# Differential attention: score maps on row halves of TensorE in two sets of PSUM banks, and the combined map turned through one bank

## Chip, cores and metric

One core of one Trainium2 chip runs the kernel. The metric is the device time of one execution in microseconds (us); lower is better. TensorE, VectorE, ScalarE, GpSimd and SyncE are written PE, DVE, ACT, POOL and SP in the profile.

## The reference, cut to what matters

One layer over 512 latent tokens (and 256 context tokens that serve as further keys): a token mixer (a Fourier group and six heads of differential attention), then a routed mixture of experts. The change is in the attention alone:

```python
def diff_attn_block(q, k, v, lam):
    s = jnp.einsum("bqhmd,bkhmd->bhmqk", q, k).astype(jnp.float32) * (DIFF_HEAD_DIM ** -0.5)
    p = jax.nn.softmax(s, axis=-1)
    a = p[:, :, 0] - lam * p[:, :, 1]
    return jnp.einsum("bhqk,bkhe->bqhe", a.astype(v.dtype), v)
```

Each head has two score maps (index m), each over 64 channels. Their softmaxes are combined with a learned factor, the combined map is multiplied by the values (128 wide), and the result is RMS-normalised per token and head. All data are float32.

## The kernel before, in words

All weights and tokens pass once: modulation vectors, the input projection (line 817), the Fourier group (lines 837 and 846), attention, modulation 4 and 5 (line 765), the output projection (line 940), routing, the experts (lines 1063 to 1092, over half of the span) and the final sum. The order of each engine's work is written out by hand, with semaphores between the engines; engines take their instructions in order.

Attention works in 24 **units**: 6 heads times 4 blocks of 128 queries, each against 768 keys. Unit n is called by `pe_unit`, `act_unit`, `dve_unit` and `pool_unit`; the first head is written out, the other five run in a hardware loop over h. A unit passes through these steps:

- POOL `stage_q` (line 1554): copies the unit's 128 query columns twice, once with the upper and once with the lower 64 partitions set to zero, so that a matmul over all 128 partitions gives one map.
- PE `scores` (lines 857 and 858): for each map m one matmul of 512 and one of 256 columns. The stationary operand is the zeroed copy, the moving one is the head's keys. Map 0 lies in PSUM banks 0 and 1, map 1 in banks 2 and 3. There is one set of them, so scores of map m of the next unit wait for this unit's exponential of map m (`exped[m]`).
- DVE (line 1233): the negated row maximum of each map, 128x768 from PSUM.
- ACT `exps` (line 596): the exponential of each map with its row sum, PSUM to SBUF (`prob`, two slots).
- DVE: reciprocals of the two sums (line 1240), the factor (line 1241) and the combination over 768 columns (line 1242), SBUF to SBUF. The DVE waits here for both exponentials of the same unit before it goes on to the next unit's maxima.
- PE `turn_probs` (line 875): six 128x128 transposes of the combined map into banks 4 and 5, two units later. ACT copies the first four out (line 601), DVE the last two (line 1225), into `aT`.
- PE `values` (line 866): six matmuls that accumulate in bank 6, three units later. ACT scales and copies the result out (line 606) and squares it with a sum (line 608).
- POOL `o_rms_` (lines 1561, 1564, 1566): mean, power of -1/2 and scaling of the result.
- PE `turn_out_rows` (line 882): one transpose into bank 7, four units later; ACT copies it to `mixT` (line 612).

On PE the order in a unit is scores of map 0, turn (n-2), scores of map 1, values (n-3), turn of the output (n-4). A float32 matmul leaves two records in the trace (two passes), a transpose one. After the loop PE finishes the last three units and runs modulation 4 and 5, which wait for the last output's copies.

Of the kernel before, what the change touches and what calls it, by code (L numbers as in the profile page):

```python
# [10 lines left out]
ALU = mybir.AluOpType  # L11
# [3 lines left out]
P = 128  # L15
# [8 lines left out]
VD = 2 * HD  # L24
# [49 lines left out]
def build(nc, A):  # L74
# [3 lines left out]
    with ctx:  # L78
# [89 lines left out]
        qz = freg[:, 0:512].rearrange("p (s m n) -> p s m n", s=2, m=2)  # L168
# [33 lines left out]
        q_staged = sem("q_staged")  # L202
        s_done = [sem("s_done0"), sem("s_done1")]
        nmax = [sem("nmax0"), sem("nmax1")]
        exped = [sem("exped0"), sem("exped1")]
        combined, at_done = sem("combined"), sem("at_done")
# [115 lines left out]
        turn_bank, half_bank, sum_bank = (0, 1, 2, 6), (3, 3, 0, 1), (4, 5, 7, 6)  # L322

# [218 lines left out]
        def _(act):  # L542
# [56 lines left out]
            def at_evac(n, qt):  # L599
                act.wait_ge(at_done, n + 1)  # L600
                act.activation(aT[:, qt % 2, 0:512], ps[:, 4], ACT.Copy).then_inc(at_out[0], 1)

            def square(n, qt):
                act.wait_ge(pv_done, n + 1)
                act.wait_ge(combined, n + 1)
                act.activation(osb[:, qt % 2], ps[:, 6, 0:VD], ACT.Copy, scale=stat[:, qt, 4:5]).then_inc(o_copied, 1)
                act.wait_ge(o_copied, n + 1)
                act.activation(junk, osb[:, qt % 2], ACT.Square, accum_out=stat[:, qt, 7:8]).then_inc(o_square, 1)

            def ot_evac(n, h, qt):  # L610
                act.wait_ge(ot_done, n + 1)
                act.activation(mixT[:, at((2 + h) * NLAT + qt * P, P)], ps[:, 7, 0:P], ACT.Copy,
                               scale=gsub[:, 1:2]).then_inc(ot_out, 1)

            def act_unit(h, u):
                n = h * NT + u
                first = isinstance(h, int) and h == 0
                if not first or u >= 2:
                    at_evac(n - 2, (u - 2) % 4)
                exps(n, h, u)  # L620
                if not first or u >= 3:
                    square(n - 3, (u - 3) % 4)
                if not first:
                    ot_evac(n - 4, h - 1, u)

            act.wait_ge(setup, 1)
            for u in range(NT):
                act_unit(0, u)
            with act.Fori(1, HEADS) as h:
                for u in range(NT):  # L630
                    act_unit(h, u)
            at_evac(UNITS - 2, 2)
            square(UNITS - 3, 1)
            ot_evac(UNITS - 4, HEADS - 1, 0)
            at_evac(UNITS - 1, 3)
            square(UNITS - 2, 2)
            ot_evac(UNITS - 3, HEADS - 1, 1)
            square(UNITS - 1, 3)
            ot_evac(UNITS - 2, HEADS - 1, 2)
            ot_evac(UNITS - 1, HEADS - 1, 3)  # L640
# [111 lines left out]
        def _(pe):  # L752
# [100 lines left out]
            def scores(n, h, qt, m):  # L853
                if m == 0:
                    pe.wait_ge(q_staged, n + 1)
                need(pe, exped[m], n)
# [4 lines left out]
            def values(n, h, qt):  # L861
                pe.wait_ge(at_out[0], n + 1)
                pe.wait_ge(at_out[1], n + 1)
                need(pe, o_copied, n)
                for k in range(NCT + NT):
                    last = mm(ps[:, 6, 0:VD], aT[:, qt % 2, k * P:(k + 1) * P], vt[:, k, at(h * VD, VD)],
                              start=(k == 0), stop=(k == NCT + NT - 1))
                last.then_inc(pv_done, 1)

            def turn_probs(n, qt):  # L870
                pe.wait_ge(combined, n + 1)
                need(pe, at_out[0], n)
                need(pe, at_out[1], n)
                for k in range(NCT + NT):
                    last = nc.tensor.transpose(psf[:, 2048 + k * P:2048 + (k + 1) * P],
                                               prob[:, qt % 2, 0, k * P:(k + 1) * P], ident)
                last.then_inc(at_done, 1)

            def turn_out_rows(n, qt):
                pe.wait_ge(o_normed, n + 1)  # L880
                need(pe, ot_out, n)
                nc.tensor.transpose(ps[:, 7, 0:P], onrm[:, qt % 2], ident).then_inc(ot_done, 1)

            def pe_unit(h, u):
                n = h * NT + u
                first = isinstance(h, int) and h == 0
                scores(n, h, u, 0)
                if not first or u >= 2:
                    turn_probs(n - 2, (u - 2) % 4)
                scores(n, h, u, 1)  # L890
                if not first or u >= 3:
                    values(n - 3, h - (1 if u < 3 else 0), (u - 3) % 4)
                if not first:
                    turn_out_rows(n - 4, u)
# [3 lines left out]
            for u in range(NT):  # L898
                pe_unit(0, u)
            with pe.Fori(1, HEADS) as h:  # L900
                for u in range(NT):
                    pe_unit(h, u)
            turn_probs(UNITS - 2, 2)
            values(UNITS - 3, HEADS - 1, 1)
            turn_out_rows(UNITS - 4, 0)
            turn_probs(UNITS - 1, 3)
            values(UNITS - 2, HEADS - 1, 2)
            turn_out_rows(UNITS - 3, 1)
            values(UNITS - 1, HEADS - 1, 3)
            turn_out_rows(UNITS - 2, 2)  # L910
            turn_out_rows(UNITS - 1, 3)
# [225 lines left out]
        def _(dve):  # L1137
# [77 lines left out]
            N_LINK = 2  # L1215

            def alink(ins, n, k):
                ins.then_inc(dve_step, 1)
                dve.wait_ge(dve_step, att0 + k + 1 + n * N_LINK)

            att0 = steps[0]

            def at_evac(n, qt):
                dve.wait_ge(at_done, n + 1)
                dve.tensor_copy(aT[:, qt % 2, 512:768], ps[:, 5, 0:256]).then_inc(at_out[1], 1)

            def dve_unit(h, u):
                n = h * NT + u
                first = isinstance(h, int) and h == 0
                st = stat[:, u]  # L1230
                for m in range(2):
                    dve.wait_ge(s_done[m], n + 1)
                    dve.tensor_reduce(st[:, m:m + 1], psf[:, 1024 * m:1024 * m + NTOK], AX, ALU.max, negate=True)\  # L1233
                       .then_inc(nmax[m], 1)
                    if m == 0 and (not first or u >= 2):
                        at_evac(n - 2, (u - 2) % 4)

                dve.wait_ge(exped[0], n + 1)
                dve.wait_ge(exped[1], n + 1)
                alink(dve.reciprocal(st[:, 4:6], st[:, 2:4]), n, 0)  # L1240
                alink(dve.scalar_tensor_tensor(st[:, 6:7], st[:, 2:3], lam[:, 4:5], st[:, 5:6], ALU.mult, ALU.mult), n, 1)
                dve.scalar_tensor_tensor(prob[:, u % 2, 0], prob[:, u % 2, 1], st[:, 6:7], prob[:, u % 2, 0],
                                         ALU.mult, ALU.add).then_inc(combined, 1)

            dve.wait_ge(setup, 1)
            for u in range(NT):
                dve_unit(0, u)
            with dve.Fori(1, HEADS) as h:
                for u in range(NT):
                    dve_unit(h, u)  # L1250
            steps[0] += N_LINK * UNITS
            at_evac(UNITS - 2, 2)
            at_evac(UNITS - 1, 3)
# [275 lines left out]
        def _(pool):  # L1529
# [22 lines left out]
            def stage_q(n, h, qt):  # L1552
                need(pool, s_done[1], n - 1)
                pool.tensor_tensor(qz[:, qt % 2], qT[:, at(h * NLAT + qt * P, P)].unsqueeze(1).broadcast_to([P, 2, P]),
                                   const[:, C_MAP:C_MAP + 2].unsqueeze(2).broadcast_to([P, 2, P]), ALU.mult)\
                    .then_inc(q_staged, 1)
# [179 lines left out]
```

## Time and profile before

| | us |
|---|---|
| median of 3 runs (lowest, highest) | 1182.46 (1181.05, 1183.55) |
| the profiled execution | 1181.87 |
| its span, first to last instruction | 1180.0 |
| mean granted TensorE clock | 0.969 of full |
| first row maximum of the attention to the last unit's (line 1233) | 262.09 to 369.54 |
| start of modulation 4 behind the attention (line 765) | 382.63 |

The profile is of one execution. Times in rows are microseconds from the start of the span. A matmul's record reaches beyond its streaming, so consecutive matmuls overlap in the list: the time that one costs PE is the distance from its start to the next start. A row "xN" merges N neighbouring instructions. In brackets stands how long the engine was idle before, and which instruction ended that.

### The profile page before, as it was taken

The numbers are of one execution on the slowest core, as the hardware profiler recorded it, in microseconds if no ns is written. First come the engines' busy times: TensorE is split into PE (matmuls) and PEld (weight loads), VectorE is DVE, ScalarE is ACT, GpSimd is POOL, SyncE is SP. The second block draws the span as 40 slices with busy tenths as digits, with TensorE's granted clock in tenths as the row PEclk, the third lists the DMA queues.
The fourth block names the chain that finished last, engine by engine and source line by source line (L and its number), as shares of the span: only waits on it lengthen the run. The fifth ranks groups of instructions, "written<-read, shape, count | busy, mean of one in ns | idle before, by whom it ended". The sixth has DMA issues, their size and how long they took to land.

```text
span 1180.0 us, 21472 instructions
## 1 busy us (share of the span) xinstructions
PE 1078.1 (91%) x6192; PEld 570.4 (48%) x6193; DVE 380.2 (32%) x966; ACT 270.8 (23%) x676; POOL 426.7 (36%) x476
## 2 busy tenths in 40 slices
PE   3799999989998998779999989999899989899865
PEld 3344444446776444445555544554455545455322
DVE  4211101017775133822322222232222222222365
ACT  3100010116776022011222211221122112122420
POOL 2011100003545031555555544555455545455200
PEclk9899999999999998979999989999999999999987
DMA  9931011054000501497998998999999999997295
GB/s 347 384 129 72 1 71 72 21 214 193 0 0 0 215 36 71 182 407 305 400 405 353 396 411 319 396 409 410 396 385 409 408 393 365 410 405 290 75 384 190
DMA packets 82605, 304.74 MB, mean 258 GB/s; under 512 B 16920, under 2 KB 17488, under 8 KB 65936
## 3 DMA queue, kind: packets, MB, share of 16 engines
q1 hardware_dynamic: 60272, 267.82, 57.8%
q0 software_dynamic: 17984, 33.63, 7.7%
q10 hardware_dynamic: 4320, 2.91, 0.9%
q8 instruction: 17, 0.28, 0.1%
q14 instruction: 12, 0.10, 0.0%
HBM read 293.76 MB, written 30.43 MB: 275 GB/s over the span
## 4 chain that ended last, share of the span: by engine, by line
PE 62%; DMA 14%; DVE 9%; issue 7%; SPq 6%; ACT 1%; POOL 0%; DVEq 0%; POOLq 0%; ACTq 0%
PE ps L1063 23%; PE ps L817 15%; PE ps L1092 11%; DMA hreg<-in_w_up 6%; PE ps L940 5%; DVE stat L1233 4%; DMA heap<-y_rows 3%; DMA heap<-in_w_mod 2%; SPq L459 2%; DMA heap<-in_w_up 2%; PE ps L765 2%; PE ps L1081 2%; SPq L463 1%; PE ps L846 1%; SPq L469 1%
## 5 line engine op out<-in xcount | busy, mean ns | idle before, releaser
L1063 PE MATMUL ps<-heap,sreg 128*64 128x256 f32 x2560 | 314.2, 389 | 17.5 <-DMA heap<-in_w_up 9.9
L1063 PEld LDWEIGHTS ps<-heap,sreg 128*64 128x64 f32 x2560 | 180.3, 139 | 147.8 <-issue 68.6
L1634 POOL DMA_INDIRECT hreg<-h_rows,take x168 | 170.3, 1014 | 59.2 <-issue 54.3
L1092 PE MATMUL ps<-heap,sreg 128*64 128x512 f32 x800 | 190.0, 596 | 0.5 <-ACT sreg L695 0.5
L817 PE MATMUL ps<-heap,hreg 128*128 128x512 f32 x416 | 183.9, 597 | 2.2 <-DVE hreg L1192 2.2
L1652 POOL DMA_INDIRECT y_rows<-freg,put x100 | 103.7, 1037 | 226.1 <-issue 219.4
L1463 DVE TENSOR_TENSOR sreg<-ps,heap 128x128 f32<-128x128 f32 x100 | 29.2, 292 | 421.7 <-ACT heap L708 421.7
L817 PEld LDWEIGHTS ps<-heap,hreg 128*128 128x128 f32 x416 | 77.9, 191 | 93.2 <-issue 91.9
L700 ACT ACTIVATE freg<-ps 128x512 f32<-128x512 f32 x100 | 59.7, 597 | 149.2 <-PE ps L1092 149.2
L1092 PEld LDWEIGHTS ps<-heap,sreg 128*64 128x64 f32 x800 | 57.6, 137 | 72.4 <-issue 58.1
L1454 DVE STREAM_TRANSPOSE sreg<-hreg 128x512 f32<-128x512 f32 x81 | 90.0, 1111 | 7.9 <-DMA hreg<-h_rows,take 7.1
L1063 PE MATMUL ps<-hreg,sreg 128*64 128x256 f32 x640 | 80.3, 395 | 10.7 <-DMA hreg<-in_w_up 10.7
L379 POOL TENSOR_TENSOR sreg<-sreg 128x256 f32<-128x256 f32 (+1 forms) x16 | 15.9, 994 | 160.8 <-DVE sreg L370 160.8
L708 ACT ACTIVATE heap<-ps 128x128 f32<-128x128 f32 x100 | 27.8, 278 | 172.3 <-PE ps L1063 172.3
L1063 PEld LDWEIGHTS ps<-hreg,sreg 128*64 128x64 f32 x640 | 45.9, 141 | 43.4 <-issue 23.9
L695 ACT ACTIVATE sreg<-ps 128x128 f32<-128x128 f32 x100 | 27.8, 278 | 168.2 <-PE ps L1081 168.2
L940 PE MATMUL ps<-heap,hreg 128*128 128x512 f32 x128 | 55.4, 593 | 0.0
L857 PE MATMUL ps<-heap,freg 128*128 (+1 forms) x96 | 49.5, 597 | 5.2 <-ACT sreg L596 3.8
L596 ACT ACTIVATE sreg<-ps,stat 128x768 f32<-128x768 f32 x48 | 43.3, 901 | 28.2 <-DVE stat L1233 27.9
L1233 DVE TENSOR_REDUCE stat<-ps 128x1 f32<-128x768 f32 x48 | 45.7, 954 | 2.0 <-PE ps L858 2.0
L358 DVE TENSOR_TENSOR sreg<-ps,freg 128x256 f32<-128x256 f32 (+1 forms) x16 | 8.9, 558 | 116.0 <-PE ps L817 116.0
L1634 POOL DMA_INDIRECT sreg<-h_rows,take x40 | 40.5, 1012 | 14.9 <-issue 14.9
(255 smaller groups left out, 964.6 us busy)
## 6 DMA issues: line engine op xcount, KB each, us to landing
heap<-in_w_down SPq DMA_DIRECT2D x63, 1024.0 KB, 14.6
heap<-in_w_gate SPq DMA_DIRECT2D x43, 1024.0 KB, 9.5
heap<-in_w_up SPq DMA_DIRECT2D x43, 1024.0 KB, 12.2
heap<-in_w_mod SPq DMA_DIRECT2D x12, 2048.0 KB, 12.3
hreg<-in_w_gate SPq DMA_DIRECT2D x20, 1024.0 KB
hreg<-in_w_up SPq DMA_DIRECT2D x20, 1024.0 KB
heap<-in_w_in SPq DMA_DIRECT2D x5, 2048.0 KB, 20.7
heap<-y_rows SPq DMA_DIRECT2D x5, 2048.0 KB, 11.2
```

Source lines behind the costliest of these rows:

```text
L596: act.activation(prob[:, qt % 2, m], psf[:, 1024 * m:1024 * m + NTOK], ACT.Exp, bias=stat[:, qt, m:m + 1], accum_out=stat[:, qt, 2 + m:3 + ...
L700: act.activation(yb[:, u], ybank(turnbuf(u)), ACT.Copy).then_inc(y_ready, 1)
L817: last = mm(ps[:, i % 4], hT[:, k, t * P:(t + 1) * P], w[:, k], start=(k == 0), stop=(k == KC - 1))
L857: mm(ps[:, 2 * m], qz[:, qt % 2, m], kT[:, at(h * NTOK, 512)], start=True, stop=True)
L940: last = mm(ps[:, 2 * (t % 2) + n], mixTv[:, c, t * P:(t + 1) * P], w[n][:, c], start=(c == 0), stop=(c == MIXC - 1))
L1063: last = mm(pair(turnbuf(u))[64 * f:64 * f + 64], xgT[:, turnbuf(u), k], gu[:, :, k, P * f:P * f + P], start=(k == 0), stop=(k == KC - 1))
L1092: last = mm(ybank(turnbuf(u - 1))[64 * n:64 * n + 64], m[:, c], dn[:, c, n * 512:(n + 1) * 512], start=(c == 0), stop=(c == 1))
L1233: dve.tensor_reduce(st[:, m:m + 1], psf[:, 1024 * m:1024 * m + NTOK], AX, ALU.max, negate=True)\
L1454: dve.transpose(xgT[:, s].rearrange("p c (a j) -> p a c j", a=2), xg(u).rearrange("p (a i c) -> p a c i", a=2, c=KC)).then_inc(xt_ready, 1)
L1463: dve.tensor_tensor(hmid[:, turnbuf(u)], pair(turnbuf(u))[:, 1], usil[:, turnbuf(u)], ALU.mult).then_inc(mid_ready, 1)
L1634: pool.indirect_dma_start(xg(u % U)[:, s * 256:s * 256 + 256], None, h2_dram.rearrange("r (q n) -> (r q) n", q=4), bass.IndirectOffsetOnAx ...
L1652: pool.indirect_dma_start(y_dram.rearrange("r (f n) -> (r f) n", f=2), bass.IndirectOffsetOnAxis(put[:, (u - 1) % U, 0:1], 0), yb[:, (u - ...
```

## The change

- The zeroed query copies and POOL's `stage_q` go. A map's scores take the 64 partitions of its own channels (`r`), so the two maps sit on the two row halves of PE's array. Scores of a unit are four matmuls: map 0 on 512 keys, map 1 on 256, map 1 on 512, map 0 on 256. A unit's two maps lie end to end in three banks (0 to 2 or 3 to 5), and units alternate between the two sets. Since the middle bank is shared, PE waits for its own second matmul (`s_part`) before the fourth, and one semaphore each (`s_done`, `nmax`, `exped`) stands for both maps.
- The combined map is turned through bank 6 alone: four transposes, which ACT copies out, then, behind the values of the unit before, two more, which DVE copies out. Values and the turned output share bank 7.
- The combination is split: DVE takes columns 0 to 511, POOL columns 512 to 767, as a product and a sum.
- DVE does reciprocals and combination of unit n-1 between the two row maxima of unit n; the output's copy (`out_evac`) moves from ACT to DVE; the turn of the output comes six units later in place of four.
- The hardware loops become written-out code.

```diff
+        def scores_of(n, m):
+            k = 1536 * (n % 2) + NTOK * m
+            return psf[:, k:k + NTOK]
...
-            def exps(n, h, qt):
-                need(act, at_done, n - 1)
+            def exps(n):
+                need(act, at_done[1], n - 1)
+                act.wait_ge(nmax, n + 1)
                 for m in range(2):
-                    act.wait_ge(nmax[m], n + 1)
-                    act.activation(prob[:, qt % 2, m], psf[:, 1024 * m:1024 * m + NTOK], ACT.Exp,
-                                   bias=stat[:, qt, m:m + 1], accum_out=stat[:, qt, 2 + m:3 + m]).then_inc(exped[m], 1)
+                    last = act.activation(prob[:, n % 2, m], scores_of(n, m), ACT.Exp, bias=stat[:, n % NT, m:m + 1],
+                                          accum_out=stat[:, n % NT, 2 + m:3 + m])
+                last.then_inc(exped, 1)
...
+            for n in range(UNITS + 3):
+                if n >= 3:
+                    out_copy(n - 3)
+                if n < UNITS:
+                    exps(n)
+                if 1 <= n <= UNITS:
+                    low_evac(n - 1)
+                if n >= 3:
+                    square(n - 3)
...
-                mm(ps[:, 2 * m], qz[:, qt % 2, m], kT[:, at(h * NTOK, 512)], start=True, stop=True)
-                mm(ps[:, 2 * m + 1, 0:256], qz[:, qt % 2, m], kT[:, at(h * NTOK + 512, 256)],
-                   start=True, stop=True).then_inc(s_done[m], 1)
+            def scores(n):
+                h, qt = n // NT, n % NT
+                need(pe, exped, n - 1)
+                for m, k0, width in ((0, 0, 512), (1, 0, 256), (1, 256, 512), (0, 512, 256)):
+                    r = slice(64 * m, 64 * m + 64)
+                    if (m, k0) == (0, 512):
+                        pe.wait_ge(s_part, n + 1)
+                    last = mm(scores_of(n, m)[:, k0:k0 + width], qT[r, h * NLAT + qt * P:h * NLAT + qt * P + P],
+                              kT[r, h * NTOK + k0:h * NTOK + k0 + width], start=True, stop=True)
+                    if (m, k0) == (1, 0):
+                        last.then_inc(s_part, 1)
+                last.then_inc(s_done, 1)
+
+            def turn_probs(n, high):
+                if high:
+                    pe.wait_ge(at_out[0], n + 1)
+                else:
+                    need(pe, at_out[1], n)
+                pe.wait_ge(combined[high], n + 1)
+                for k in range(4, 6) if high else range(4):
+                    last = nc.tensor.transpose(ps[:, 6, k % 4 * P:k % 4 * P + P], prob[:, n % 2, 0, k * P:(k + 1) * P], ident)
+                last.then_inc(at_done[high], 1)
...
+            for n in range(UNITS + 6):
+                if n < UNITS:
+                    scores(n)
+                if n >= 6:
+                    turn_out_rows(n - 6, min(n - 3, UNITS))
+                if 2 <= n < UNITS + 2:
+                    turn_probs(n - 2, 0)
+                if 3 <= n < UNITS + 3:
+                    values(n - 3, n - 5)
+                if 2 <= n < UNITS + 2:
+                    turn_probs(n - 2, 1)
...
+            def combine_low(n):
+                dve.wait_ge(recips, n + 1)
+                p0, p1 = (prob[:, n % 2, m, 0:512] for m in range(2))
+                dve.scalar_tensor_tensor(p0, p1, stat[:, n % NT, 6:7], p0, ALU.mult, ALU.add).then_inc(combined[0], 1)
...
+            for n in range(UNITS + 6):
+                if n >= 6:
+                    out_evac(n - 6)
+                if n < UNITS:
+                    row_max(n, 0)
+                if 1 <= n <= UNITS:
+                    reciprocals(n - 1)
+                    combine_low(n - 1)
+                if n < UNITS:
+                    row_max(n, 1)
+                if 2 <= n < UNITS + 2:
+                    high_evac(n - 2)
...
+            def combine_high(n):
+                pool.wait_ge(recips, n + 1)
+                p0, p1 = (prob[:, n % 2, m, 512:768] for m in range(2))
+                link(pool.tensor_scalar(p1, p1, stat[:, n % NT, 6:7], None, ALU.mult))
+                pool.tensor_tensor(p0, p0, p1, ALU.add).then_inc(combined[1], 1)
...
+            for n in range(UNITS + 3):
+                if n < UNITS:
+                    combine_high(n)
+                if n >= 3:
+                    o_rms_(n - 3)
```

## Rows read from the trace of the kernel before

**Rows 1.** Stretch: us, busy PE, PEld, DVE, ACT, POOL, then clock, DMA share, GB/s

```profile
330.00:350.00 20.00, 20.00 (x114) 14.99 (x114) 14.48 (x27) 15.22 (x42) 9.08 (x16) 1.00 0.00 0
```

**Rows 2.** Timeline of PE, one unit: start, length, instruction

```profile
325.13 1.02 PE L857 MATMUL ps<-heap,freg 128*128 x2
...
326.42 0.82 PE L875 MATMUL ps<-const,sreg 128*128 128x128 f32 x6
327.08 1.02 PE L857 MATMUL ps<-heap,freg 128*128 x2
...
328.37 1.50 PE L866 MATMUL ps<-heap,freg 128*128 x12
329.71 0.27 PE L882 MATMUL ps<-const,freg 128*128 128x128 f32 x1
329.82 0.59 PE L857 MATMUL ps<-heap,freg 128*128 x1
```

**Rows 3.** Timeline of DVE, the same unit

```profile
325.97 0.17 DVE L1240 RECIPROCAL stat<-stat 128x2 f32<-128x2 f32 x1 [1.13 <-ACT sreg L596]
...
326.43 1.02 DVE L1242 SCALAR_TENSOR_TENSOR sreg<-sreg,stat 128x768 f32<-128x768 f32 x1
327.37 0.95 DVE L1233 TENSOR_REDUCE stat<-ps 128x1 f32<-128x768 f32 x1
328.23 0.41 DVE L1225 COPY freg<-ps 128x256 f32<-128x256 f32 x1
328.57 0.96 DVE L1233 TENSOR_REDUCE stat<-ps 128x1 f32<-128x768 f32 x1
```

**Rows 4.** Timeline of ACT, the same unit

```profile
324.88 0.90 ACT L596 ACTIVATE sreg<-ps,stat 128x768 f32<-128x768 f32 x1 [0.23 <-DVE stat L1233]
...
329.56 0.90 ACT L596 ACTIVATE sreg<-ps,stat 128x768 f32<-128x768 f32 x1 [0.22 <-DVE stat L1233]
```

**Rows 5.** Timeline of PE where matmuls use parts of the array

```profile
251.96 7.11 PE L765 MATMUL ps<-heap,grow 128*32 128x256 f32 x128
...
569.28 0.33 PE L1081 MATMUL ps<-const,sreg 128*128 128x128 f32 x1
569.54 1.95 PE L1063 MATMUL ps<-heap,sreg 128*64 128x256 f32 x16
```

**Rows 6.** Timeline of all engines, first units of the attention

```profile
262.09 0.96 DVE L1233 TENSOR_REDUCE stat<-ps 128x1 f32<-128x768 f32 x1 [1.77 <-PE ps L858]
...
267.74 0.90 ACT L596 ACTIVATE sreg<-ps,stat 128x768 f32<-128x768 f32 x1 [2.48 <-DVE stat L1233]
...
269.72 0.17 DVE L1240 RECIPROCAL stat<-stat 128x2 f32<-128x2 f32 x1 [1.15 <-ACT sreg L596]
```

**Rows 7.** Groups of DVE by shape: count, busy us, mean ns, idle before

```profile
L1242 DVE SCALAR_TENSOR_TENSOR sreg<-sreg,stat 128x768 f32<-128x768 f32 x24 | 24.4, 1018 | 0.8
L1519 DVE SCALAR_TENSOR_TENSOR heap<-heap,wkf 128x512 f32<-128x512 f32 x24 | 18.0, 752 | 11.4 <-DMA heap<-y_rows 10.8
```

**Rows 8.** Groups of POOL by shape: count, busy us, mean ns, idle before

```profile
L1561 POOL TENSOR_SCALAR stat<-stat 128x1 f32<-128x1 f32 x24 | 16.1, 669 | 55.2 <-ACT freg L608 55.2
L1614 POOL TENSOR_SCALAR heap<-const,heap 128x128 f16<-128x128 f32 x8 | 10.4, 1313 | 7.1 <-DVE heap L1384 7.1
L379 POOL TENSOR_TENSOR sreg<-sreg 128x256 f32<-128x256 f32 x8 | 5.8, 725 | 97.1 <-DVE sreg L370 97.1
```

**Rows 9.** Timeline of POOL, the unit of rows 2

```profile
326.76 0.74 POOL L1561 TENSOR_SCALAR stat<-stat 128x1 f32<-128x1 f32 x1 [2.27 <-ACT freg L608]
...
328.21 0.40 POOL L1566 TENSOR_TENSOR freg<-grow,stat 128x128 f32<-128x128 f32 x1
```

**Rows 10.** Timeline of all engines, end of the attention

```profile
369.54 0.95 DVE L1233 TENSOR_REDUCE stat<-ps 128x1 f32<-128x768 f32 x1
...
381.01 0.19 POOL L1561 TENSOR_SCALAR stat<-stat 128x1 f32<-128x1 f32 x1 [0.82 <-ACT freg L608]
...
382.63 1.65 PE L765 MATMUL ps<-heap,grow 128*32 128x256 f32 x16
```

More of the change, by code:

```diff
@@ L604, in square, with out_copy @@
+            def out_copy(n):
                 act.wait_ge(pv_done, n + 1)
[L605 to L606 removed]
+                act.wait_ge(recips, n + 1)
+                need(act, o_normed, n - 1)
+                act.activation(osb[:, n % 2], ps[:, 7, 0:VD], ACT.Copy, scale=stat[:, n % NT, 4:5]).then_inc(o_copied, 1)
+            def square(n):
                 act.wait_ge(o_copied, n + 1)
[L608 removed]
@@ L610, in ot_evac @@
[L610 to L624, printed above, removed]
@@ L626, in _ @@
-            act.wait_ge(setup, 1)
[L627 to L639, printed above, removed]
@@ L850, in _, with values @@
                 modulation(m)
[L853 to L856, printed above, removed]
-                mm(ps[:, 2 * m], qz[:, qt % 2, m], kT[:, at(h * NTOK, 512)], start=True, stop=True)
-                mm(ps[:, 2 * m + 1, 0:256], qz[:, qt % 2, m], kT[:, at(h * NTOK + 512, 256)],
-                   start=True, stop=True).then_inc(s_done[m], 1)
-            def values(n, h, qt):
+            def scores(n):
[19 more added lines that the diff above has]
+                last.then_inc(at_done[high], 1)
+            def values(n, turned):
+                h = n // NT
                 pe.wait_ge(at_out[0], n + 1)
@@ L864, in values @@
                 need(pe, o_copied, n)
+                need(pe, ot_out, turned)
                 for k in range(NCT + NT):
-                    last = mm(ps[:, 6, 0:VD], aT[:, qt % 2, k * P:(k + 1) * P], vt[:, k, at(h * VD, VD)],
+                    last = mm(ps[:, 7, 0:VD], aT[:, n % 2, k * P:(k + 1) * P], vt[:, k, h * VD:h * VD + VD],
                               start=(k == 0), stop=(k == NCT + NT - 1))
                 last.then_inc(pv_done, 1)
[L870 to L877, printed above, removed]
@@ L879, in turn_out_rows @@
-            def turn_out_rows(n, qt):
+            def turn_out_rows(n, copied_):
                 pe.wait_ge(o_normed, n + 1)
+                pe.wait_ge(o_copied, copied_)
                 need(pe, ot_out, n)
[L882 to L894, printed above, removed]
+                nc.tensor.transpose(ps[:, 7, 256:256 + P], onrm[:, n % 2], ident).then_inc(ot_done, 1)
@@ L896, in _ @@
             pe.wait_ge(fmix_ready, 2)
             pe.wait_ge(mod_ready, 5)
[L898 to L908, printed above, removed]
@@ L1212, in _ @@
                 modulation_out(m)
[L1215 to L1243, printed above, removed]
@@ L1245, in _, with high_evac @@
-            dve.wait_ge(setup, 1)
[L1246 to L1253, printed above, removed]
+            def high_evac(n):
+                dve.wait_ge(at_done[1], n + 1)
+                need(dve, pv_done, n - 1)
+                dve.tensor_copy(aT[:, n % 2, 512:768], ps[:, 6, 0:256]).then_inc(at_out[1], 1)
@@ new lines, in out_evac, with row_max @@
+            def out_evac(n):
+                dve.wait_ge(ot_done, n + 1)
+                c = (2 + n // NT) * NLAT + n % NT * P
+                dve.tensor_scalar(mixT[:, c:c + P], ps[:, 7, 256:256 + P], gsub[:, 1:2], None, ALU.mult).then_inc(ot_out, 1)
+            def row_max(n, m):
+                dve.wait_ge(s_done, n + 1)
+                last = dve.tensor_reduce(stat[:, n % NT, m:m + 1], scores_of(n, m), AX, ALU.max, negate=True)
+                if m:
+                    last.then_inc(nmax, 1)
@@ new lines, in reciprocals @@
+            def reciprocals(n):
+                st = stat[:, n % NT]
+                dve.wait_ge(exped, n + 1)
+                link(dve.reciprocal(st[:, 4:6], st[:, 2:4]))
+                dve.scalar_tensor_tensor(st[:, 6:7], st[:, 2:3], lam[:, 4:5], st[:, 5:6], ALU.mult, ALU.mult).then_inc(recips, 1)
+            def combine_low(n):
+                dve.wait_ge(recips, n + 1)
+                p0, p1 = (prob[:, n % 2, m, 0:512] for m in range(2))
+                dve.scalar_tensor_tensor(p0, p1, stat[:, n % NT, 6:7], p0, ALU.mult, ALU.add).then_inc(combined[0], 1)
@@ L1567, in o_rms_ @@
                     .then_inc(o_normed, 1)
-            att0 = steps[0]
-            pool.wait_ge(g_done, NT)
-            pool.wait_ge(turn_out, sum(1 for x in plan_proj["pe"] if x))
-            stage_q(0, 0, 0)
-            def pool_unit(h, u, last=False):
-                n = h * NT + u
-                first = isinstance(h, int) and h == 0
-                if not last:
-                    stage_q(n + 1, h + (1 if u == NT - 1 else 0), (u + 1) % NT)
-                if not first or u >= 3:
-                    o_rms_(n - 3, (u - 3) % 4)
@@ L1582, in _ @@
-            for u in range(NT):
-                pool_unit(0, u)
-            with pool.Fori(1, HEADS - 1) as h:
-                for u in range(NT):
-                    pool_unit(h, u)
-            for u in range(NT):
-                pool_unit(HEADS - 1, u, last=(u == NT - 1))
-            o_rms_(UNITS - 3, 1)
-            o_rms_(UNITS - 2, 2)
-            o_rms_(UNITS - 1, 3)
-            steps[0] += UNITS
-            pool.wait_ge(s_done[1], UNITS)
+            for n in range(UNITS + 3):
[3 more added lines that the diff above has]
+                    o_rms_(n - 3)
```

43 lines of the change are left out of this document (17 added, 26 removed).

## The prediction

> **What bounds the kernel now.** I read the stretches first, to find the attention's steady part, then the chain of waits inside it, then the timeline of each engine over one unit. The stretch view shows PE busy for all of 20 us, with VectorE at 14.5, ScalarE at 15.2 and GpSimd at 9.1 us, the full clock and no transfers [rows 1]. The chain of waits names VectorE's maxima and ScalarE's exponentials there, and no matmul; so two candidates have to be held apart, and the timelines do it.
>
> PE's unit runs from 325.13 to 329.82, which is 4.69 us [rows 2]. Its pieces by distance of starts: scores of a map 1.29, turn 0.66, scores of the other map 1.29, values 1.34, output turn 0.11; together 4.69. Nothing is left over: PE is streaming all the time, so it cannot run a unit faster than this with these instructions.
>
> VectorE and ScalarE close a loop of their own [rows 3, 4]: second maximum to its exponential 328.57 to 329.56, 0.99; exponential to reciprocal 324.88 to 325.97, 1.09; reciprocal to combination 0.46; combination to first maximum 0.94; to the copy 0.86; to the second maximum 0.34. The sum is 4.68. No matmul ends any of these waits. **Two bounds thus lie within 0.01 us of each other**, and a change gains only if it shortens both. This one touches both.
>
> Over the stage: the first maximum starts at 262.09 [rows 6], the last unit's at 369.54 [rows 10], 107.45 us for 23 distances (4.67 each), and then 13.09 us to the start of modulation 4 at 382.63.
>
> **PE after the change.** Scores keep their columns, but each map uses 64 of the array's rows. If both halves stream at once, each carries 768 columns, so a unit's scores cost 1.29 in place of 2.58 us. The trace has no matmuls on row halves. Its nearest rows are column tiles: 128 records of 256 columns, four column groups at a time, take 7.11 us, 0.056 each, where one such pass alone costs 1.29/6 = 0.215 [rows 2, 5]; that is 3.9 of 4 ways. The bounds are therefore 1.29 (both halves) and 2.58 (no overlap; below 1.29 the column count excludes a gain). I take 1.29, by the nearest row. The four matmuls are ordered so that each half gets 512 and 256 columns; the wait for the second one falls while the first, twice as long, still streams, so it costs nothing with overlap, and only the fourth matmul and what follows stand behind it. Changing between tiled and full use is priced by the experts' turn: 569.28 to 569.54 is 0.26 us, of which 0.11 is streaming, so 0.15 [rows 2, 5]; once per unit it stays below 0.3 even if paid both ways. The other matmuls and transposes keep their counts. Sum: 1.29 + 0.15 + 0.66 + 1.34 + 0.11 = 3.55 us.
>
> **VectorE and ScalarE after it.** Exponentials now wait for both maxima (the maps share a bank), run back to back, and the reciprocals of unit n-1 follow the first maximum of unit n. The loop is: second maximum to exponential 0.99 [rows 3, 4]; the pair of exponentials to the reciprocals 267.74 to 269.72, 1.98 [rows 6]; reciprocal to combination 0.46 [rows 3]; combination of 512 columns, then the next second maximum. That combination is priced by the row of the same shape, 752 ns against 1018 for 768 [rows 7], 0.27 less, so 0.94 - 0.27 = 0.67 to the next start. Sum: 0.99 + 1.98 + 0.46 + 0.67 = 4.10 us. The first maximum (0.86), the copy of two turned blocks (0.34) and the output's copy (at most 0.34, half that copy's columns) together take 1.54, and lie beside the 1.98 of the exponentials. ScalarE's own sum falls, since the output's copy leaves it.
>
> PE's 3.55 leaves 0.55 us of each 4.10. That pays for the round trip of bank 6: four transposes, ScalarE's copy, two transposes, VectorE's copy. The values of the unit before (1.34) lie between the two groups of transposes. ScalarE's copy waits in its queue behind both exponentials, and PE's second group waits for it, with the next scores queued behind that; two sets of banks let those scores be a unit ahead of the maxima, so a few tenths there are covered. If the cover were gone, scores would come late by what is over, and the output's copy and first maximum of the next unit with them.
>
> **GpSimd.** `stage_q` goes (a 128x256 operation per unit), two operations of 256 columns come. The sum is bounded by the 725 ns of a 128x256 addition [rows 8]. The product has no row; the nearest are 0.19 us for one column [rows 10] and 1.31 for 128 columns with a float16 result [rows 8], that is 0.2 to 2.6 for 256. I take 0.6, as it reads one operand fewer than the addition, which is nearest in shape and type. With the normalisation (326.76 to 328.61, less 0.55 of blocked time as below, 1.3 [rows 9]) GpSimd needs 0.6 + 0.73 + 1.3 = 2.6 and may wait 0.75 for the port: 3.4 of 4.10 us. It is hidden, and the turn of the high part comes most of a unit later.
>
> The waiting is seen in rows: GpSimd's one-column operation takes 0.74 us where it starts inside VectorE's combination, and 0.19 where VectorE is idle [rows 3, 9, 10]. The split halves start on the same event, so GpSimd's runs behind VectorE's and not beside it. The Trainium skill ("SBUF — State Buffer", section "Who interferes with whom") says that a VectorE instruction with two SBUF inputs and a GpSimd one that reads SBUF exclude each other, and that the first to issue holds the port; the row agrees for the order that it shows, and the opposite order is a rival below.
>
> **The sum.** 23 distances of 4.10 are 94.3 us in place of 107.45: 13.1 less. The tail gets longer: the last unit has both exponentials behind its second maximum (1.98 in place of 1.09) where one lay beside it before, and I add this 0.9: 13.1 - 0.9 = 12.2 us. What follows (modulation, output projection, experts) starts earlier by as much; transfers were at zero in the stretch [rows 1], so none is late. 1181.87 - 12.2 = 1169.7 against the profiled execution, which lies 0.59 under the median shown; on the median 1170.3.
>
> **The rivals.**
> 1. *Half an overlap.* If the two passes of a matmul hold back the next matmul's start, the halves overlap only in part: a pass of 512 columns costs 2 x 0.215 = 0.43, and starts in order leave four of these end to end, 1.72 us, with the short ones beside them. PE then needs 3.98, and with the handovers I estimate 4.18 a unit: 23 x 0.08 = 1.8 more, 1172. The Trainium skill ("TensorE: Matmul & The Clock Gate", Part 3) has matmuls start and end in program order. The 3.9 of 4 ways of the column groups speak against it mattering here [rows 5].
> 2. *No overlap on row halves, slower.* PE's unit becomes 2.58 + 0.15 + 0.66 + 1.34 + 0.11 = 4.84 and binds: 23 x 4.84 = 111.3, 3.9 more than now; with the tail's 0.9 and bank 6's round trip, which then adds to a full PE, some 6 in all: 1188. It decides as soon as scores cost over 2.4 us. For it: no row shows such halves. Against it: column groups do overlap.
> 3. *GpSimd takes the port first.* If its product precedes VectorE's combination, that loop grows by 0.6 to 4.7 us, and the gain is gone: 23 x 0.03 and the tail's 0.9 more than now, 1184. Against it: VectorE waits for its own preceding instruction, the shortest handover there is.
> 4. *GpSimd's product at its upper bound*, 2.6 us: GpSimd needs 5.4 a unit and binds; 23 x 0.73 = 17 and the tail's 0.9 more than now, 1200.
> 5. *Another handover eats part of it*, a unit at 4.4, 23 x 0.3 = 6.9 above the forecast: 1177.
>
> **Chances.** Forecast 0.58, half an overlap 0.13, no overlap 0.09, port 0.07, GpSimd's product 0.05, other handover 0.08. About 0.2% (2.4 us) is what a measurement can tell from no change. Faster: 0.58 + 0.13 + 0.08 and a part of the port case, 0.80; the same 0.05; slower 0.15. The range takes in the forecast with 0.15 us a unit to either side (3.5 us), rival 1 and rival 5 with some 2 beyond it: 1166 to 1179.
>
> **What would show it.** Right: in the changed profile, the starts of the two maps' first passes within some hundredths of a microsecond; maxima 4.1 us apart; gaps of about half a microsecond on PE per unit; VectorE's idle time in front of the reciprocal, ended by ScalarE; the 512-column combination at 0.75. Wrong: scores of map 1 starting where map 0 ends, combinations longer than 0.8, idle time in front of the transposes ended by GpSimd, or a PE without gaps at over 4.5 us a unit.

## The result, and the profile after

The changed kernel takes 1177.89 us (median of 10 runs, 1174.13 to 1179.54) against 1183.62 for the kernel before on the same chip: a ratio of 0.9952, 95% interval 0.9933 to 0.9971. That is 5.7 us faster, where the prediction had 12.2. In a second set of runs it gave 1178.23 against 1184.59, 0.9949 (0.9928 to 0.9970). The sign was right, the size was less than half.

The view by stretch, the counterpart of [rows 1]: us, busy PE, weight loads, DVE, ACT, POOL, then clock, DMA share, GB/s.

```profile
330.00:350.00 20.00, 19.60 (x126) 13.99 (x124) 16.10 (x34) 13.01 (x37) 15.24 (x22) 1.00 0.01 1
```

PE is still busy for nearly all of the time, although each map's scores now stream on half the array. ScalarE is freer (13.0 in place of 15.2 us), and GpSimd fuller (15.2 in place of 9.1). The groups of the attention's stretch by shape: count, busy us, mean ns, idle before and what ended it.

```profile
L848 PE MATMUL ps<-heap 64*128 64x512 f32 x96 | 39.0, 643 | 3.7 <-ACT sreg L599 2.4 <-DVE modc L1161 1.4
L1538 POOL TENSOR_SCALAR sreg<-sreg,stat 128x256 f32<-128x256 f32 x24 | 35.6, 1484 | 94.9 <-DVE stat L1217 94.9
L1222 DVE SCALAR_TENSOR_TENSOR sreg<-sreg,stat 128x512 f32<-128x512 f32 x24 | 18.0, 752 | 0.8
L1539 POOL TENSOR_TENSOR sreg<-sreg 128x256 f32<-128x256 f32 x24 | 17.4, 725 | 2.0
L1205 DVE TENSOR_SCALAR hreg<-ps,gsub 128x128 f32<-128x128 f32 x24 | 8.4, 351 | 20.4 <-PE ps L879 20.4
```

The combination of 512 columns costs 0.752 us and GpSimd's addition 0.725, both as forecast from [rows 7, 8]. The last row is the first surprise: VectorE sat idle for 20.4 us, 0.85 a unit, in front of the output's copy. The timeline of PE over one unit, the counterpart of [rows 2]:

```profile
313.41 1.90 PE L848 MATMUL ps<-heap 64*128 64x512 f32 x8
315.24 0.33 PE L879 MATMUL ps<-const,freg 128*128 128x128 f32 x1
315.40 0.60 PE L861 MATMUL ps<-const,sreg 128*128 128x128 f32 x4
316.10 1.58 PE L871 MATMUL ps<-heap,freg 128*128 128x128 f32 x12
317.51 0.38 PE L861 MATMUL ps<-const,sreg 128*128 128x128 f32 x2
```

By starts: scores 1.83 (313.41 to 315.24), turned output 0.16, four turned blocks and a gap 0.70, values 1.41, two turned blocks 0.32 to the next scores at 317.83; together 4.42. The weight loads of the same unit show what the matmuls hide:

```profile
313.41 0.73 PEld L848 LDWEIGHTS ps<-heap 64*128 64x128 f32 x6 [0.17 <-issue]
314.61 0.29 PEld L848 LDWEIGHTS ps<-heap 64*128 64x128 f32 x2 [0.47 <-PE ps L848]
...
316.07 1.42 PEld L871 LDWEIGHTS ps<-heap,freg 128*128 128x128 f32 x12 [0.31 <-issue]
```

The weights of three score matmuls (two passes each) go in within 0.73 us; those of the fourth come only after an idle 0.47 that PE's own matmuls end. The values' first weights come after another idle 0.31. What that second wait is for stands in VectorE's timeline, the counterpart of [rows 3]:

```profile
313.44 0.95 DVE L1209 TENSOR_REDUCE stat<-ps 128x1 f32<-128x768 f32 x1
314.30 0.41 DVE L1200 COPY freg<-ps 128x256 f32<-128x256 f32 x1
315.60 0.35 DVE L1205 TENSOR_SCALAR hreg<-ps,gsub 128x128 f32<-128x128 f32 x1 [0.89 <-PE ps L879]
315.87 0.95 DVE L1209 TENSOR_REDUCE stat<-ps 128x1 f32<-128x768 f32 x1
316.74 0.16 DVE L1216 RECIPROCAL stat<-stat 128x2 f32<-128x2 f32 x1
...
317.18 0.75 DVE L1222 SCALAR_TENSOR_TENSOR sreg<-sreg,stat 128x512 f32<-128x512 f32 x1
317.85 0.95 DVE L1209 TENSOR_REDUCE stat<-ps 128x1 f32<-128x768 f32 x1
```

The output is turned at 315.24, VectorE copies it from 315.60 to 315.95, and only at 316.10 do the values start. In the code the values of an iteration wait (`ot_out`) for the copy of the output turned in that same iteration, as both share bank 7. So PE's turn, VectorE's copy and PE's values make one ring with the scores: 1.83 + 0.36 (turn to copy) + 0.50 (copy to values) + 1.41 + 0.32 = 4.42. Second maxima are 4.41 us apart (313.44 and 317.85), as the first ones are in the whole steady part, where 4.69 was before and 4.10 forecast.

The chain of waits puts the bound on PE, too. Over twenty microseconds of the stage it names PE lines alone, where it named maxima and exponentials before. It does not name VectorE's copy, so that the copy belongs to the ring has to be shown by an experiment (number 3):

```profile
by line: PE ps L848 42.4%; PE ps L871 34.9%; PE ps L861 15.3%; PE ps L879 6.5%; issue 2.5%
```

At the end of the attention, the counterpart of [rows 10] (timeline of all engines):

```profile
364.42 0.95 DVE L1209 TENSOR_REDUCE stat<-ps 128x1 f32<-128x768 f32 x1
...
374.15 0.30 PE L879 MATMUL ps<-const,freg 128*128 128x128 f32 x1 [0.99 <-POOL freg L1548]
...
374.99 1.58 PE L871 MATMUL ps<-heap,freg 128*128 128x128 f32 x12 [0.54 <-DVE hreg L1205]
...
379.11 1.27 PE L753 MATMUL ps<-heap,grow 128*32 128x256 f32 x18
```

First maxima run from 263.35 to 364.42: 101.07 us for 23 distances in place of 107.45, 6.4 saved. From the last one to modulation 4 it is 14.69 us in place of 13.09, 1.6 given back. The stage's net gain is 4.8, which the 5.7 of the medians agrees with.

### The profile page after: what moved, and what is told of

Read it like the earlier page. It is cut to its first block, busy times and chain, and to the rows that moved or that the text cites. A ratio compares the mean times of both kernels' runs of the same rounds, so it can differ in the third digit from the quotient of the medians.

```text
span 1175.5 us, 21255 instructions
## 1 busy us (share of the span) xinstructions
PE 1071.4 (91%) x6192; PEld 562.2 (48%) x6193; DVE 379.4 (32%) x990; ACT 259.3 (22%) x652; POOL 453.7 (39%) x500
## 4 chain that ended last, share of the span: by engine, by line
PE 70%; DMA 14%; SPq 6%; DVE 4%; issue 4%; ACT 1%; POOL 1%; ACTq 0%; POOLq 0%; DVEq 0%
PE ps L1045 23%; PE ps L805 15%; PE ps L1074 11%; DMA hreg<-in_w_up 6%; PE ps L922 5%; PE ps L848 4%; DMA heap<-y_rows 3%; PE ps L871 3%; DMA heap<-in_w_mod 2%; SPq L462 2%; DMA heap<-in_w_up 2%; PE ps L1063 2%; PE ps L753 2%; PE ps L861 1%; PE ps L834 1%
## 5 line engine op out<-in xcount | busy, mean ns | idle before, releaser
L1045 PE MATMUL ps<-heap,sreg 128*64 128x256 f32 x2560 | 312.5, 387 | 19.3 <-DMA heap<-in_w_up 12.2
L1538 POOL TENSOR_SCALAR sreg<-sreg,stat 128x256 f32<-128x256 f32 x24 | 35.6, 1484 | 94.9 <-DVE stat L1217 94.9
L848 PE MATMUL ps<-heap 64*128 64x512 f32 (+1 forms) x192 | 47.3, 544 | 3.7 <-ACT sreg L599 2.4
```

What stands on the lines that cost most here:

```text
L848: last = mm(scores_of(n, m)[:, k0:k0 + width], qT[r, h * NLAT + qt * P:h * NLAT + qt * P + P], kT[r, h * NTOK + k0:h * NTOK + k0 + width], ...
L1045: last = mm(pair(turnbuf(u))[64 * f:64 * f + 64], xgT[:, turnbuf(u), k], gu[:, :, k, P * f:P * f + P], start=(k == 0), stop=(k == KC - 1))
L1538: link(pool.tensor_scalar(p1, p1, stat[:, n % NT, 6:7], None, ALU.mult))
```

## The experiments

Two suspects stand in the ring: the late fourth score matmul, and the output's copy between turn and values. All ratios below are to the kernel before on the same chip. Unit means the steady distance of first maxima. Where an expectation speaks of the third experiment, with both edits, it means number 4 here.

**1. The short matmul first.** In the changed kernel the first matmul (512 columns, map 0) is twice as long as the second (256, map 1), on whose end the fourth waits. By the trace's records the short one's second pass ends at 314.12, the long one's at 314.54, and the fourth's weights start at 314.61.

```diff
-for m, k0, width in ((0, 0, 512), (1, 0, 256), (1, 256, 512), (0, 512, 256)):
+for m, k0, width in ((1, 0, 256), (0, 0, 512), (1, 256, 512), (0, 512, 256)):
```

> Only the order of a unit's four score matmuls changes: map 1 on 256 keys first, then map 0 on 512. Theory A (matmuls report in program order, so the semaphore behind the 256-column matmul fires only when the 512-column one before it has ended; the fourth matmul then starts 0.23 us late and without its weights loaded ahead, 0.11): scores fall from 1.83 to about 1.49 us, a unit from 4.41 to about 4.1 us, where VectorE and ScalarE bind; the time falls by 6 to 8 us against the changed kernel, to 0.989 to 0.991 of the kernel before. Theory B (VectorE and ScalarE bind already: second maximum, two exponentials, reciprocal, combination, 4.41 us): a unit stays at 4.41 us, ratio 0.995. Theory C (the fourth matmul is late because row halves change over slowly): its start stays 0.23 us late and a unit stays at 4.41 us.

Measured: 1166.23 us, ratio 0.9866 (0.9842 to 0.9890), unit 4.08. Scores take 1.49 (311.59 to 313.08). PE and its weight loads in the timelines of this kernel:

```profile
311.59 1.56 PE L848 MATMUL ps<-heap 64*128 64x256 f32 x8
313.08 0.33 PE L879 MATMUL ps<-const,freg 128*128 128x128 f32 x1
...
315.67 1.56 PE L848 MATMUL ps<-heap 64*128 64x256 f32 x8
```

```profile
315.67 1.16 PEld L848 LDWEIGHTS ps<-heap 64*128 64x128 f32 x8 [0.17 <-issue]
```

All eight weight loads now stand in one row, with no idle time listed among them. From first maximum to modulation 4 the profile has 108.0 us in place of 115.8, so the stage gained 7.8, as expected. The median fell by more; the rest lies outside the stage and was not traced to a cause.

**2. The same order, with the wait moved to the long one.** This tells the wait apart from the order itself.

```diff
 # on top of experiment 1
-                    if (m, k0) == (1, 0):
+                    if (m, k0) == (0, 0):
                         last.then_inc(s_part, 1)
```

> The first experiment's order of the four score matmuls (short one first), but the wait of the fourth is for the second, the long one, in place of the first. In the first experiment the fourth matmul started 0.97 us after the first; the long one's second pass ended, by its modelled end, 1.12 after the first's start. Theory A (in the changed kernel the fourth matmul waits for the end of the long one beside the short one, and starts without its second pass's weights loaded ahead): with this wait the delay is back, the fourth starts 1.2 after the first, its two passes lie 0.32 apart, the scores take 1.80 to 1.85, maxima 4.38 to 4.42 apart, ratio to before 0.993 to 0.997. Theory B (the order alone made the scores shorter, through the array or the banks, and no wait): scores 1.49, maxima 4.08 apart, ratio 0.985 to 0.989.

Measured: 1176.85 us, 0.9943 (0.9926 to 0.9961), unit 4.40, scores 1.82 (311.18 to 313.00). The weight loads look like the changed kernel's again:

```profile
311.18 0.73 PEld L848 LDWEIGHTS ps<-heap 64*128 64x128 f32 x6 [0.17 <-issue]
312.37 0.29 PEld L848 LDWEIGHTS ps<-heap 64*128 64x128 f32 x2 [0.46 <-PE ps L848]
```

The first experiment's gain is gone although the order is the better one. So the 0.33 us comes with the wait for the long matmul's end. In the changed kernel the signal hangs on the short matmul, yet the wait ends only 0.07 us behind the end of the long one ahead of it, as it does here 0.06 behind it (312.31 to 312.37). In experiment 1 it ends 0.06 behind the end of the short one (312.29 to 312.35), while the long one still runs.

**3. The output's turn out of the ring.** The turn goes to the free half of bank 6, behind the values, and VectorE copies it behind the high part's copy. The values then wait for no copy of the same iteration; the first transposes of the next iteration wait for it instead. (Modulations 4 and 5 swap banks for it.) PE's part of the edit:

```diff
-                if n >= 6:
-                    turn_out_rows(n - 6, min(n - 3, UNITS))
                 if 2 <= n < UNITS + 2:
                     turn_probs(n - 2, 0)
                 if 3 <= n < UNITS + 3:
-                    values(n - 3, n - 5)
+                    values(n - 3)
+                if n >= 6:
+                    turn_out_rows(n - 6, min(n - 1, UNITS))
...
```

> The turned output goes to the upper half of bank 6, between the values and the last two transposes; VectorE copies it out behind the high part, so no copy of the same unit stands between PE's turn and its values any more. Modulation 4 and 5 change banks to keep their waits. Theory A2 (PE's ring is scores, output turn, VectorE's copy, values, transposes): PE's gap of 0.26 us in front of the values goes, a unit falls from 4.41 to 4.1 to 4.15 us, the time by 6 to 7 us against the changed kernel, ratio 0.989 to 0.991. Theory B (VectorE and ScalarE bind): a unit stays at 4.41 us, ratio 0.995.

Measured: 1169.38 us, 0.9898 (0.9879 to 0.9918), unit 4.08, with the scores still at 1.83. PE's timeline has no gap left outside the scores:

```profile
312.26 1.89 PE L848 MATMUL ps<-heap 64*128 64x512 f32 x8
314.09 0.66 PE L862 MATMUL ps<-const,sreg 128*128 128x128 f32 x4
314.58 1.50 PE L871 MATMUL ps<-heap,freg 128*128 128x128 f32 x12
315.92 0.27 PE L879 MATMUL ps<-const,freg 128*128 128x128 f32 x1
316.03 0.38 PE L862 MATMUL ps<-const,sreg 128*128 128x128 f32 x2
```

The pieces are 1.83 + 0.49 + 1.34 + 0.11 + 0.31 = 4.08. Either repair alone thus opens the ring.

**4. Both repairs.** The edits of experiments 1 and 3 together.

> Both edits together. If PE's ring was the bound and VectorE with ScalarE come next at 4.1 us, this gives little over either edit alone: a unit of 4.07 to 4.13 us, PE with gaps of 0.3 us and more, ratio 0.988 to 0.991. If each edit frees its own share of PE and nothing else binds, a unit of 3.85 us, ratio 0.985. If Theory B holds, 4.41 us and 0.995.

Measured: 1167.30 us, 0.9879 (0.9857 to 0.9901), unit 4.08. The second repair adds nothing to the first. Something else stands at 4.08, and PE waits for it: from the start of the scores to the next transposes it takes 1.75 us (314.40 to 316.15) where the scores need 1.49. Experiments 6 and 7 look for it.

**5. Do the halves overlap at all?** Both maps read the first 64 rows, so the second map's own channels are left out of the scores.

```diff
-                    r = slice(64 * m, 64 * m + 64)
+                    r = slice(0, 64)
```

> Both maps are computed from the first map's 64 partitions, so the second map's scores are left out and the four matmuls share one row half. If the overlap of the halves is what shortened the scores, they run one behind another: scores 2.6 to 2.7 us, a unit 5.2 to 5.3 us, about 18 to 20 us over the changed kernel. If halves do not overlap in the changed kernel either, nothing changes: 1.83 and 4.41 us.

Measured: scores 2.78 us (312.53 to 315.31), unit 5.36, modulation 4 at 405.70 us in place of 379.11. The whole took 1224.13 in a single run, but the attention's results are other ones and can send tokens to other experts later, so only the stage compares. Without the overlap the same four matmuls cost 0.95 us a unit more. In the changed kernel the two halves run side by side. The first passes of the two maps start 7 ns apart (313.412 and 313.419), and the view of the stretch from 313.5 to 313.6 finds two matmuls at work:

```profile
313.41 0.69 PE L848 MATMUL ps<-heap 64*128 64x512 f32 x2
```

**6. What the split of the combination is worth.** All 768 columns on VectorE again, GpSimd's part gone and PE's wait for it with it, once on the changed kernel and once on that of experiment 1.

```diff
-                pe.wait_ge(combined[high], n + 1)
+                pe.wait_ge(combined[0], n + 1)
...
-                p0, p1 = (prob[:, n % 2, m, 0:512] for m in range(2))
+                p0, p1 = (prob[:, n % 2, m] for m in range(2))
...
-                if n < UNITS:
-                    combine_high(n)
```

> The changed kernel with all 768 columns of the combination on VectorE again and GpSimd's product and addition gone (same result). Price of the 256 columns on VectorE: 1018 - 752 = 0.27 us a unit in its loop. Theory A (in the changed kernel the ring through PE binds: scores 1.83, output turn, its copy, values 1.41, transposes, 4.41; VectorE's and ScalarE's loop has 4.08 and so 0.3 to spare): the loop becomes 4.08 + 0.27 = 4.35, still under the ring, so the maxima stay 4.41 to 4.45 us apart and the time within 2 us of the changed kernel's (ratio to before 0.994 to 0.997). Theory B (the split of the combination is what the change gained): maxima 4.41 + 0.27 = 4.68 apart, 6 us slower, ratio 1.000.

> The first experiment (short matmul first in the scores) with the whole combination on VectorE. Theory A (with the scores at 1.49 the loop of VectorE and ScalarE binds, at 4.08): the 0.27 us shows in full, maxima 4.35 apart, 23 x 0.27 = 6 us slower than the first experiment's kernel, ratio to before 0.991 to 0.993. Theory B (PE's ring still binds there): maxima stay at 4.08 to 4.15, ratio 0.986 to 0.988.

Measured on the changed kernel: 1176.69 us, 0.9953 (0.9934 to 0.9972), unit 4.41: no difference. On experiment 1: 1173.67 us, 0.9928 (0.9906 to 0.9950), unit 4.34 in place of 4.08. VectorE's timeline there shows the loop closed by ScalarE:

```profile
312.06 0.17 DVE L1216 RECIPROCAL stat<-stat 128x2 f32<-128x2 f32 x1 [0.39 <-ACT sreg L599]
...
312.51 1.02 DVE L1222 SCALAR_TENSOR_TENSOR sreg<-sreg,stat 128x768 f32<-128x768 f32 x1
313.45 0.95 DVE L1209 TENSOR_REDUCE stat<-ps 128x1 f32<-128x768 f32 x1
```

The split is worth the forecast 0.27 us a unit, but only where that loop is the bound. In the changed kernel it bought nothing.

**7. Both maxima first.** VectorE takes both maxima of unit n ahead of the reciprocals and the combination of unit n-1, so the exponentials no longer wait for that combination. Once on experiment 4, once on experiment 1.

```diff
                     row_max(n, 0)
+                    row_max(n, 1)
                 if 1 <= n <= UNITS:
                     reciprocals(n - 1)
                     combine_low(n - 1)
-                if n < UNITS:
-                    row_max(n, 1)
```

> The third experiment (short matmul first, output turn in bank 6) with VectorE's order changed: both maxima of unit n, then reciprocals and combination of unit n-1. The exponentials then no longer wait for the combination of the unit before. Theory A (in the third experiment the loop maximum, exponentials, reciprocal, combination, maximum binds, at 4.08): that loop is cut; what is left is PE's own work, 1.49 + 0.66 + 1.41 + 0.25 and handovers, maxima 3.80 to 3.95 apart, 23 x 0.2 = 4 to 6 us faster than the third experiment, ratio to before 0.982 to 0.985. Theory B (PE's round trip of bank 6 binds there): the later combination puts the turns later, maxima 4.08 or more, ratio 0.987 to 0.992.

> The same order of VectorE with the first experiment alone (short matmul first, output turn in bank 7 before the values, as in the changed kernel). The output's copy stands between PE's turn and PE's values. If that ring (1.49 + 0.36 + 0.35 + 0.15 + 1.41 + 0.31 = 4.07) binds once VectorE's loop is cut: maxima 3.98 to 4.08 apart, up to 2 us faster than the first experiment, ratio to before 0.984 to 0.987. If the ring is no bound: as the run before this one, 3.80 to 3.95.

Measured on experiment 4: 1160.64 us, 0.9821 (0.9798 to 0.9844), unit 3.82; this is the fastest kernel of the study. On experiment 1, with the turn still in bank 7: 1167.05 us, 0.9866 (0.9842 to 0.9890), unit 4.08, just as without the new order. PE of the fastest:

```profile
313.01 0.63 PE L862 MATMUL ps<-const,sreg 128*128 128x128 f32 x4
313.47 1.50 PE L871 MATMUL ps<-heap,freg 128*128 128x128 f32 x12
314.81 0.27 PE L879 MATMUL ps<-const,freg 128*128 128x128 f32 x1
314.92 0.38 PE L862 MATMUL ps<-const,sreg 128*128 128x128 f32 x2
315.23 1.56 PE L848 MATMUL ps<-heap 64*128 64x256 f32 x8
316.83 0.63 PE L862 MATMUL ps<-const,sreg 128*128 128x128 f32 x4
```

One unit there is 0.46 + 1.34 + 0.11 + 0.31 + 1.60 = 3.82, and VectorE is busy 18.99 of 20 us (330 to 350). The 1.60 are not the scores alone, which took 1.49 in experiment 1. The transposes behind them wait (`ot_out`) for VectorE's copy of the turned output, and that copy ends at 316.73, 0.10 before they start. VectorE (DVE) and GpSimd (POOL) ahead of that:

```profile
314.93 0.40 POOL L1548 TENSOR_TENSOR freg<-grow,stat 128x128 f32<-128x128 f32 x1
```

```profile
314.96 0.39 DVE L1218 SCALAR_TENSOR_TENSOR stat<-stat,lam 128x1 f32<-128x1 f32 x1
315.38 0.75 DVE L1223 SCALAR_TENSOR_TENSOR sreg<-sreg,stat 128x512 f32<-128x512 f32 x1
316.05 0.42 DVE L1200 COPY freg<-ps 128x256 f32<-128x256 f32 x1
316.39 0.34 DVE L1206 TENSOR_SCALAR hreg<-ps,gsub 128x128 f32<-128x128 f32 x1
```

VectorE's one-column factor takes 0.39 us here and ends when GpSimd's scaling does; in the changed kernel it takes 0.22. That this delay is what PE's wait of about 0.1 us comes from was not tried. So even the fastest kernel has a wait left on PE.

In the last unit of the run on experiment 1, GpSimd's product starts where VectorE is idle (358.84 to 360.02):

```profile
359.08 0.93 POOL L1537 TENSOR_SCALAR sreg<-sreg,stat 128x256 f32<-128x256 f32 x1
```

Behind the first ring thus stood two more bounds at the same place: the ring with short scores (4.08 in the run on experiment 1) and the loop of maxima, exponentials and combination (4.08 in experiment 4). Only both removed at once let the unit fall.

**8. The changed kernel again**, to see what its late start is worth.

> The changed kernel itself, to see how far two profiled executions of it agree ahead of the attention and in it. If the stage repeats: maxima 4.41 apart, 101 us from first to last maximum within 1 us, ratio to before 0.993 to 0.997. If the 1.3 us by which its first maximum started later than before came from the change, it starts at 263.3 again; if it is the spread of executions, anywhere from 261 to 264.5, as in the other experiments.

Measured: unit 4.41, 100.63 us from first to last maximum, tail 14.68 again, but the first maximum at 261.82. Over all twelve profiles of this case it lies between 261.39 and 264.34. The 1.3 us by which the first profile started late (263.35 against 262.09 in [rows 6]) is the spread of executions and no cost of the change.

## Why the prediction was right or wrong

- **Two bounds close together, both shortened:** borne out in its direction. The gain has the forecast sign, PE's unit and, in experiments 1 and 4, the other loop got shorter, and the halves do overlap: 2.78 us of scores in experiment 5 become 1.49 in experiment 1. That both were bounds before was read from the rows and not tried.
- **Scores on PE, the step that failed.** The prediction had 1.29 + 0.15 and said that the fourth matmul's wait falls "while the first, twice as long, still streams, so it costs nothing with overlap". That took it that the short one reports while the long one still streams. It does not: the wait ends when the first one ends, and the scores are 1.83 against 1.44. Experiment 1 takes the wait away (1.49, near the forecast), experiment 2 puts it back. The fourth's weights begin 0.49 us after the short matmul's end by its record (314.12 to 314.61) and 0.07 after the long one's. The Trainium skill ("TensorE: Matmul & The Clock Gate", Part 3) has matmuls end in program order. By that rule a signal on the short one waits for the long one ahead of it, and the trace agrees. I had used the rule for starts alone.
- **The output's copy, the second step that failed.** The prediction laid it "beside the 1.98 of the exponentials" and so at nothing. In VectorE's queue it does lie there; but PE's values of the same iteration wait for it. 0.86 us pass from turn to values, of which 0.60 are covered by the turn itself and four turned blocks (0.16 + 0.44), and 0.26 are idle PE. I followed who waits *ahead* of the moved copy on VectorE, not who waits *for* it on PE. Experiment 3 shows it: with the copy out of the way the unit is 4.08 even with the slow scores.
- **PE's slack of 0.55.** With both added, PE's unit is 3.55 + 0.39 + 0.26 = 4.20. The other 0.22 of the 4.42 are the output's turn (0.16 for 0.11), the turned blocks (0.76 for 0.66) and the values (1.41 for 1.34). Even the fastest kernel needs 3.82 in place of 3.55: scores with the change of rows behind them 1.49 (forecast 1.44), about 0.11 of wait for VectorE's copy, and turned blocks 0.77 (forecast 0.66), the last of them ahead of the next half-row scores. The prediction priced one change of rows a unit, where there are two; that the second is what costs the 0.11 of the turned blocks was not tried by itself.
- **The loop of VectorE and ScalarE, 4.10:** right in size, and not the bound. Experiments 1 and 4 run at 4.08, by 1.04 + 1.91 + 0.46 + 0.67 in the first of them against the forecast 0.99 + 1.98 + 0.46 + 0.67.
- **GpSimd:** the order of the port was right and the product's price too low. The product starts at 312.83, inside VectorE's combination (312.77 to 313.52), and takes 1.48 us. Beside an idle VectorE, in the last unit of experiment 7's second run, it takes 0.93, where 0.6 was assumed; the other 0.55 are blocked time, as much as the prediction read from the one-column operation. At 15.24 of 20 us GpSimd stays hidden. Rivals 3 and 4 are refuted by it for this kernel, rival 2 by experiment 5. The opposite order, on which rival 3 rests, does occur in the fastest kernel, but there it stretches VectorE's short factor and not its combination.
- **The tail:** 1.6 longer in both profiles, where 0.9 was forecast. The rest is, in part at least, the same ring: the last values (374.99 above) stand 0.54 us idle until the output's copy, and the turn before it 0.99 for GpSimd's normalisation.
- **The sum:** 23 x (4.41 - 4.10) = 7.1 us too few, less 0.4 for quicker first units, and 0.7 more in the tail: 12.2 - 7.4 = 4.8. The time of rival 5 (4.4 a unit, 1177) is what came, and its "another handover" has two names now; it had a chance of 0.08. The mechanism of rival 1 (order among the matmuls) was there in another place than it said. The long matmul's passes did not hold back the short one issued behind it, whose second pass starts at 313.74, ahead of the long one's second (313.95). The halves overlap in the first pair, and the loss is one wait. What writing out the loops did by itself was not tried; the stage's rows account for the 4.8 without it.

## What to carry to other kernels

When matmuls run side by side on parts of the array and a semaphore hangs on one of them, issue the short one first, or count with the end of the long one ahead of it. When a copy moves to another engine, list not only what stands before it in the new queue but every wait on its signal, in the same iteration above all, and add the ring up from turn to consumer. After a bound is removed, look for others close to each other: here two stood at 4.08 behind the one at 4.41, and repairs of one of the two each looked worthless beside 1166.23 us (1167.30 and 1167.05), where both together gave 1160.64.

## What was not expected of the hardware

- A wait for a matmul of 256 columns ended only when the 512-column one issued just ahead of it on the other half of the rows had ended: by the records' modelled ends 0.42 us late (314.12 to 314.54).
- The first matmul after such a wait has its two passes 0.32 us apart, in the changed kernel (314.61 and 314.93) as in experiment 2 (312.371 and 312.691), where passes that run on lie 0.215 apart for 256 columns (1.29/6 in [rows 2]). Its second weights begin to load 0.11 us behind the start of its first pass (314.72), where in experiment 1 they begin with it (312.56 both). That is 0.1 of the 0.33 us.
- GpSimd's product of 256 float32 columns with a scalar from memory takes 0.93 us with VectorE idle, more than its addition of two such tiles (0.725).
- The wait between GpSimd and VectorE goes either way: VectorE's one-column factor takes 0.39 us in place of 0.22 where it starts 0.03 behind GpSimd's scaling, and GpSimd's product 1.48 in place of 0.93 where it starts 0.06 behind VectorE's combination.
